# An expert-gather kernel: another buffer layout, an earlier chain for the first tile, ten buffers from gather 31

**Profile.** One profiled execution on the slowest core, in us unless ns is written; L12 is line 12 of the kernel. 1 busy time (PEld: TensorE's weight loads), 2 busy tenths in 40 slices (PEclk: granted clock), 3 DMA queues, 4 the chain that ended last, 5 costly groups with the idle time before them and its releaser, 6 DMA issues.

```text
span 974.2 us, 13809 instructions
## 1 busy us (share of the span) xinstructions
PE 738.4 (76%) x4618; PEld 381.0 (39%) x4618; DVE 591.3 (61%) x1472; ACT 384.4 (39%) x1175; POOL 298.8 (31%) x317
## 2 busy tenths in 40 slices
PE   6999989989897967764856765866865856766664
PEld 4777767577564523311411311412411411211121
DVE  2121453564547788588577767777766766754454
ACT  2141533232235454546644334335334334333344
POOL 3100010203232533343343434333433343333330
PEclk9999999999998976866685755755755855555555
DMA  9932229638999799999999999999999999999993
GB/s 335 305 104 87 87 87 286 253 137 318 394 423 354 284 424 427 425 427 427 424 427 425 428 425 428 425 427 423 428 425 427 426 428 427 425 428 427 426 426 160
DMA packets 67675, 347.44 MB, mean 357 GB/s; under 512 B 8931, under 2 KB 14150, under 8 KB 30726
## 3 DMA queue, kind: packets, MB, share of 16 engines
q0 software_dynamic: 42352, 306.16, 75.5%
q1 hardware_dynamic: 25120, 40.34, 12.3%
q10 hardware_dynamic: 134, 0.08, 0.0%
HBM read 344.03 MB, written 3.54 MB: 357 GB/s over the span
## 4 chain that ended last, share of the span: by engine, by line
DMA 46%; PE 32%; DVE 9%; issue 7%; ACT 6%; ACTq 0%; DVEq 0%; POOL 0%; POOLq 0%
DMA uv<-in_peer_uv,idx 45%; PE ps L676 10%; PE ps L1101 5%; PE ps L1113 2%; DVE uv L2003 2%; PE ps L1025 2%; PE ps L1078 2%; PE ps L668 1%; PE ps L767 1%; ACT acts L1419 1%; ACT wz L1422 1%; ACT h L1457 1%; ACT acts L1411 1%; PE ps L786 1%; ACT L1411 1%
## 5 line engine op out<-in xcount | busy, mean ns | idle before, releaser
L2003 DVE CUSTOM_DVE_ANT_0 uv<-ps,uv 128x1024 f32<-128x1024 f32 x288 | 350.1, 1222 | 197.5 <-DMA uv<-in_peer_uv,idx 172.6
L637 POOL DMA_INDIRECT uv<-in_peer_uv,idx x288 | 276.2, 959 | 468.8 <-PE ps L1101 403.9
L1101 PE MATMUL ps<-uv,wz 128*32 128x256 f32 x2304 | 265.3, 547 | 200.5 <-ACT wz L1422 199.7
L1411 ACT ACTIVATE acts<-dots 128x1 f32<-128x1 f32 x288 | 58.2, 202 | 378.2 <-DVE dots L2003 377.9
L1101 PEld LDWEIGHTS ps<-uv,wz 128*32 128x32 f32 x2304 | 53.8, 129 | 381.1 <-ACT wz L1422 357.9
L676 PE MATMUL ps<-hT,ring 128*128 128x256 f32 (+2 forms) x512 | 123.0, 399 | 0.0
L676 PEld LDWEIGHTS ps<-hT,ring 128*128 128x128 f32 x512 | 96.1, 190 | 22.6 <-issue 1.0
L1422 ACT ACTIVATE wz<-cst,acts 128x32 f32<-128x32 f32 x288 | 92.5, 321 | 9.4
L1419 ACT ACTIVATE acts<-acts,wT 128x1 f32<-128x1 f32 x288 | 84.8, 295 | 9.3
L1078 PE MATMUL ps<-hla,e 128*128 128x512 f32 x160 | 78.2, 580 | 11.0 <-DVE dots L2003 11.0
L1078 PE MATMUL ps<-hlb,e 128*128 128x512 f32 x128 | 74.4, 680 | 0.0
(11 more groups left out here) (340 smaller groups left out, 741.6 us busy)
## 6 DMA issues: line engine op xcount, KB each, us to landing
ring<-in_w_in SPq DMA_DIRECT2D x8, 2048.0 KB, 8.2
uv<-in_peer_uv,idx POOLq DMA_INDIRECT x288, 20.2
ring<-in_w_out SPq DMA_DIRECT2D x2, 2048.0 KB, 8.1
tslot<-in_w_out SPq DMA_DIRECT2D x2, 2048.0 KB, 19.5
tslot<-in_w_branch_a SPq DMA_DIRECT2D x2, 1024.0 KB, 10.6
tslot<-in_w_branch_b SPq DMA_DIRECT2D x1, 2048.0 KB, 17.5
tslot<-in_w_peer_q SPq DMA_DIRECT2D x1, 2048.0 KB, 8.2
ring<-in_w_peer_q SPq DMA_DIRECT2D x1, 2048.0 KB, 10.2
```

The lines of the kernel that those rows point to most:

```text
L637: pool.indirect_dma_start(uv[s][:, :], None, peer_uv, bass.IndirectOffsetOnAxis(ap=idx[:, u, at:at + 1], axis=0)).then_inc(uv_landed[s], 16)
L1101: ins = pe.matmul(ps[32 * c:32 * c + 32, bank, c0:c0 + 256], wz[q % NS], uv[s][:, D + 256 * c:D + 256 * c + 256], start=opens, stop=True, ...
L1411: act.activation(acts[:, 0, s:s + 1], dots[:, s:s + 1], ACT.Gelu).then_inc(gelu_done, 1)
L2003: dve.tensor_tensor_reduce(u, rows, u, 1.0, 0.0, ALU.mult, ALU.add, dots[:, s:s + 1]).then_inc(dotted, 1)
```

**Old kernel.**

- time, median of 3: 974.69 us (974.17 to 978.77)
- profiled execution: 976.88 us, its span 974.2 us
- PE busy: 738.4 us (76%)
- DVE busy: 591.3 us (61%)
- ACT busy: 384.4 us (39%)
- POOL busy: 298.8 us (31%)
- chain that ended last: DMA 46%, PE 32%, DVE 9%, issue 7%, ACT 6%
- mean granted TensorE clock: 0.749

**Reference program.**

```python
m = sigmoid(gate_a) * (ya @ w_branch_a) + sigmoid(gate_b) * (yb @ w_branch_b)
x = x + m @ w_out
h = rms_norm(x, g_norm_ffn)
q = (h @ w_q).reshape(T, 8, 2, 64)
s = einsum('thcd,hcnd->thcn', q, sub_keys)
sv, si = top_k(s, 16)
cand = sv[:, :, 0, :, None] + sv[:, :, 1, None, :]
fv, fpos = top_k(cand, 16)                 # expert numbers eidx from si and fpos
wts = softmax(fv)
act = gelu(einsum('thkd,td->thk', u[eidx], h))
out = einsum('thk,thkd->td', wts * act, v[eidx])
```

**Modification.**

- The four buffers of the first gathers lie in ring slots 1 and 2, where the columns of the second gate's weights were, and not in tslot 2 and ring slot 1. Tslot 2 keeps the second half of w_out (`wo1`), which so is no longer loaded twice; only its first half (`wo0b`) is reloaded, into tslot 0. `hlb` and buffers 4 to 6 move as well.
- The second gates are computed in the order 0 to 7; gather 0 waits for gate 3, gather 2 for gate 7.
- The output quarters are taken in the order 2, 3, 0, 1 of their columns.
- Tile A's chain (wA, tA, pq1, ps1, routing, la1) stands one gather earlier, and some merges one earlier.
- The quarters of tile B's output product run whole behind combines 21, 22, 23 and 24, where they ran in halves behind 22 to 29; VectorE drains them in steps 28, 29, 29 and 31, on a semaphore of their own.
- Ten buffers are used from gather 31, where it was 34.

```diff
--- before.py
+++ after.py
@@ -104,7 +104,7 @@
     return np.concatenate([c[k] for k in CST] + [e8], 1)
 
 
-SECOND_GATES = (4, 5, 6, 7, 0, 1, 2, 3)
+SECOND_GATES = (0, 1, 2, 3, 4, 5, 6, 7)
 
 
 def psum_jobs():
@@ -146,7 +146,7 @@
 RING = 3
 UNITS = [("kv", 0, None), ("q", 1, None), ("vb", 2, None), ("gb", 0, "kv2"), ("qkb", 1, "qc3"), ("ga0", 2, "vbT3"),
          ("ga1", 0, "gb3"), ("gr0", 1, "qb1"), ("gr1", 2, "ga3"), ("wa", 3, "pvB"), ("wb", 4, "pvB"), ("wo0", 0, "ga7"),
-         ("wo1", 5, "o2"), ("wq0", 6, "o1"), ("wq1", 0, "woC"), ("wo0b", 2, "gr7"), ("wo1b", 3, "za7")]
+         ("wo1", 5, "o2"), ("wq0", 6, "o1"), ("wq1", 0, "woC"), ("wo0b", 3, "za7")]
 SLOT_OF = {n: s for n, s, _ in UNITS}
 
 NS = 8
@@ -156,14 +156,14 @@
 NQ = N_UNITS * GROUPS
 SUM_AT = {C: ((4, 0),) * 4, A: ((6, 0), (6, 256), (7, 0), (7, 256)), B: ((4, 0), (4, 256), (5, 0), (6, 0))}
 NB = 10
-EARLY, WIDER = 16, 34
+EARLY, WIDER = 16, 31
 
 
 def slot_of(q):
 
     if q < EARLY:
         return q % 4
-    return (8, 9, 0, 1, 2, 3)[(q - EARLY) % 6] if q < WIDER else (4, 5, 6, 7, 8, 9, 0, 1, 2, 3)[(q - WIDER) % NB]
+    return (8, 9, 0, 1, 2, 3)[(q - EARLY) % 6] if q < WIDER else (4, 5, 6, 7, 1, 2, 3, 8, 9, 0)[(q - WIDER) % NB]
 
 
 USES = [sum(slot_of(p) == slot_of(q) for p in range(q + 1)) for q in range(NQ)]
@@ -186,13 +186,15 @@
 SPREAD_OF = [sum(p <= q for p in SPREADS) - 1 for q in range(NQ)]
 
 
+QUARTER = (2, 3, 0, 1)
+
 HALF_ROUTE = (((0, 1, 2, 3), (4, 5, 6, 7), (8, 9, 10, 11), (12,)),
               ((0, 1), (2, 3), (4, 5), (6, 7), (8, 9), (10,), (11,), (12,)))
-ROUTE_FROM = (22, 30, 38)
+ROUTE_FROM = (21, 30, 38)
 FIRST_ROUTE = {ROUTE_FROM[w] + i: (w, steps) for w in range(2) for i, steps in enumerate(HALF_ROUTE[w])}
 
 
-QUARTER_AT = (15, 16, 18, 20)
+QUARTER_AT = (14, 15, 17, 19)
 NORM_AT, HIGH_AT, LOW_AT = (27, 56), (28, 66), (30, 74)
 
 
@@ -227,14 +229,15 @@
 
 WORK = []
 MERGES = [f"z{_s}{_m}" for _s in "ab" for _m in range(KT)]
-MERGE_AT = (-1, -1, 0, 1, 2, 3, 3, 4, 5, 6, 7, 7, 8, 9, 10, 10)
+MERGE_AT = (-1, -1, 0, 1, 2, 3, 3, 4, 5, 5, 6, 7, 7, 8, 9, 9)
 for _i, _z in enumerate(MERGES):
     WORK += [(_z, "v", MERGE_AT[_i], MERGE_AT[_i] + 2, (5, 6, 7, 2)[_i % 4])]
-WORK += [("wA0", "v", 13, 14, 5), ("wA1", "v", 14, 15, 6), ("wA2", "v", 16, 17, 7), ("wA3", "v", 18, 19, 5),
-         ("tA0", "a", 15, 16, 2), ("tA1", "a", 16, 17, 2), ("tA2", "a", 18, 19, 6), ("tA3", "a", 19, 20, 2),
-         ("pq1", "a", 20, 21, 3), ("ps1", "a", 21, 21, 7), ("la1", "v", 25, 25, 2), ("lb1", "v", 37, 37, 5)]
-for _i, _b in enumerate((6, 5, 6, 7)):
-    WORK += [(f"wB{_i}", "v", 23 + 2 * _i, (25, 27, 29, 31)[_i], _b)]
+WORK += [("wA0", "v", 12, 13, 5), ("wA1", "v", 13, 14, 6), ("wA2", "v", 15, 16, 7), ("wA3", "v", 17, 18, 5),
+         ("tA0", "a", 14, 15, 2), ("tA1", "a", 15, 16, 2), ("tA2", "a", 17, 18, 6), ("tA3", "a", 18, 19, 2),
+         ("pq1", "a", 19, 20, 3), ("ps1", "a", 20, 20, 7), ("la1", "v", 24, 24, 2), ("lb1", "v", 37, 37, 5)]
+SECOND_PIECES = ((21, 21), (22, 22), (23, 23), (24, 24))
+for _i, (_b, _drain) in enumerate(zip((6, 5, 3, 7), (28, 29, 29, 31))):
+    WORK += [(f"wB{_i}", "b", SECOND_PIECES[_i][1], _drain, _b)]
 WORK += [("hB0", "a", 57, 57, 5), ("hB1", "a", 58, 58, 4), ("pq2", "a", 33, 34, 5), ("ps2", "a", 35, 36, 5),
          ("fq0", "a", 36, 37, 4)]
 for _n in range(2, N_UNITS):
@@ -245,14 +248,16 @@
 WORK += [(f"fq{_i}", "a", FULL_AT[_i] + 4, FULL_AT[_i] + 5, 7) for _i in range(1, 4)] + [("fq4", "a", NQ, NQ, 7)]
 WORK.sort(key=lambda w: w[2])
 WORK_AT = {w[0]: i for i, w in enumerate(WORK)}
-WORK_DRAINS = {e: [w[0] for w in WORK if w[1] == e] for e in "va"}
-WORK_ORDINAL = {n: i + 1 for e in "va" for i, n in enumerate(WORK_DRAINS[e])}
+WORK_DRAINS = {e: [w[0] for w in WORK if w[1] == e] for e in "vab"}
+WORK_ORDINAL = {n: i + 1 for e in "vab" for i, n in enumerate(WORK_DRAINS[e])}
 
 
 def pieces_of(job, last):
 
     if job == "pq1":
-        return 16, 18, 19, 20
+        return 15, 17, 18, 19
+    if job[:2] == "wB":
+        return SECOND_PIECES[int(job[2])]
     if job == "wA1":
         return last, last
     return (last - 1, last) if job[0] == "w" or job[:2] == "pq" else (last,)
@@ -362,9 +367,9 @@
         tslots = [nc.alloc_sbuf_tensor_at(f"tslot{i}", [P, 4096], F32, offset=t) for i, t in enumerate(t_at)]
         wz = [wz_all[:, s, :] for s in range(NS)]
         (uv0, uv1), _ = place(ring_at + 16384, ("uv0", [P, 2 * D]), ("uv1", [P, 2 * D]))
-        (uv2, uv3), _ = place(t_at[2], ("uv2", [P, 2 * D]), ("uv3", [P, 2 * D]))
-        (hlb, uv4), _ = place(ring_at + 32768, ("hlb", [P, 2, D], F32R), ("uv4", [P, 2 * D]))
-        (uv5, uv6), _ = place(t_at[0], ("uv5", [P, 2 * D]), ("uv6", [P, 2 * D]))
+        (uv2, uv3), _ = place(ring_at + 32768, ("uv2", [P, 2 * D]), ("uv3", [P, 2 * D]))
+        (hlb, uv4), _ = place(t_at[0], ("hlb", [P, 2, D], F32R), ("uv4", [P, 2 * D]))
+        (uv5, uv6), _ = place(t_at[2], ("uv5", [P, 2 * D]), ("uv6", [P, 2 * D]))
         (uv7,), _ = place(mt_at, ("uv7", [P, 2 * D]))
         (h2, hla), _ = place(t_at[1], ("h2", [P, 2, D]), ("hla", [P, 2, D], F32R))
         (uv8,), _ = place(yat_at, ("uv8", [P, 2 * D]))
@@ -372,7 +377,7 @@
         (gffn,), at = place(marks["s0"] + 4096, ("gffn", [P, D]))
         assert at <= marks["st"]
         hl = (hla, hlb)
-        uv = (uv2, uv3, uv0, uv1, uv4, uv5, uv6, uv7, uv8, uv9)
+        uv = (uv0, uv1, uv2, uv3, uv4, uv5, uv6, uv7, uv8, uv9)
         xq = (h2[:, 0, :].rearrange("p (q e) -> p q e", q=4), h2[:, 1, :].rearrange("p (q e) -> p q e", q=4),
               xqc[:, :].rearrange("p (q e) -> p q e", q=1))
         eps = stat[:, 3, 0:1]
@@ -426,7 +431,8 @@
         fv_ready, w_exp, routed = sem("fv_ready"), sem("w_exp"), sem("routed")
         listed, weights_listed = sem("listed"), sem("weights_listed")
         work_filled = sem("work_filled")
-        work_drained = {"v": sem("work_drained_v"), "a": sem("work_drained_a")}
+        work_drained = {"v": sem("work_drained_v"), "a": sem("work_drained_a"),
+                        "b": sem("second_tile_drained")}
         spread, dotted, gelu_done, factored, wz_ready, combined = (sem(k) for k in (
             "spread", "dotted", "gelu_done", "factored", "wz_ready", "combined"))
         xq_ready, acc_read = sem("xq_ready"), sem("acc_read")
@@ -616,10 +622,10 @@
                     pool.wait_ge(listed, lists_made(u))
                 if q == 0:
 
-                    pool.wait_ge(filled, AT["woC"] + 1)
+                    pool.wait_ge(filled, AT["gr3"] + 1)
                 if q == 2:
 
-                    pool.wait_ge(filled, AT["gr3"] + 1)
+                    pool.wait_ge(filled, AT["gr7"] + 1)
                 if q == EARLY:
 
                     pool.wait_ge(work_filled, WORK_AT["zb7"] + 1)
@@ -1032,10 +1038,11 @@
                 if part == 0:
                     unit_ready(pe, "wq0")
                 work_need(pe, f"tA{part}")
-                for k in (2 * part, 2 * part + 1):
+                k0 = 2 * QUARTER[part]
+                for k in (k0, k0 + 1):
                     for hh in range(2):
                         ins = pe.matmul(bank[:, hh * P:hh * P + P], w[:, k, hh * P:hh * P + P],
-                                        hT[:, k, COL[A]:COL[A] + P], start=(k == 0 and hh == 0), stop=True,
+                                        hT[:, k, COL[A]:COL[A] + P], start=(part == 0 and k == k0 and hh == 0), stop=True,
                                         skip_group_check=True)
                 return ins
 
@@ -1105,7 +1112,8 @@
 
             def out_quarter(out, t, i, part):
 
-                unit = f"wo{i // 2}b"
+                i = QUARTER[i]
+                unit = ("wo0b", "wo1")[i // 2]
                 unit_ready(pe, unit)
                 w = slot(unit, KT)
                 for k in range(4 * part, 4 * part + 4):
@@ -1127,7 +1135,7 @@
 
                 work_need(pe, f"wA{i}")
                 for m in range(2):
-                    c0 = 256 * i + m * P
+                    c0 = 256 * QUARTER[i] + m * P
                     ins = pe.transpose(out[:, m * P:m * P + P], x[:, A, c0:c0 + P], ident)
                 return ins
 
@@ -1390,7 +1398,8 @@
             def quarter_squares(i):
 
                 work_need(act, f"wA{i}")
-                cols = slice(256 * i, 256 * i + 256)
+                c0 = 256 * QUARTER[i]
+                cols = slice(c0, c0 + 256)
                 act.activation(h2[:, A, cols], x[:, A, cols], ACT.Square, scale=D ** -0.5,
                                accum_out=fst[:, A, 1, i:i + 1]).then_inc(quarter_ssq, 1)
 
@@ -1431,7 +1440,7 @@
                 bank = work_take(act, job)
                 if job[0] == "t":
                     for m in range(2):
-                        k = 2 * n + m
+                        k = 2 * QUARTER[n] + m
                         ins = act.activation(hT[:, k, COL[A]:COL[A] + P], bank[:, m * P:m * P + P], ACT.Copy,
                                              scale=gT[:, 8 + k:9 + k])
```

(5 more changed lines are left out.)

**Predicted.** From about 345 us gathers bound the kernel, DMA engines full at 428 GB/s. Scores at 293 us, gather 31 at 313, plus 7.4 gives 320.4 against 327.2: 6.8 us gained, 968 us predicted, range 963.5 to 973.5.

**Outcome.** The kernel needs nearly the same time, 0.30% less.

The changed kernel takes 973.12 us (median, 971.34 to 974.88), the kernel before, measured beside it, 976.24 us (973.35 to 979.04). The ratio is 0.9970, 95% interval 0.9962 to 0.9978: 0.3% faster, 3.1 us by the medians, where 6.8 us were forecast. The profiled execution took 974.26 us.

What follows compares the result with a forecast made beforehand.

Steps and rivals of the forecast that it cites:

- The cause of the gain: Gather 34 waits for tile B's last output product, at 327.18 us; asking it after combine 24, not 29, brings gathers forward.
- when the first full-rate gather goes out: Gather 31 at about 313 us, three more gathers 7.4 us: 320.4 against 327.2, a gain of 6.8 us.
- Idle time of TensorE that was to be removed: Before tile A's scores: some TensorE idle time goes (2.6 us in 265 to 280 alone), helping scores leave at 293, not 296.85.
- The stretch behind the scores: From scores at 293 us: combines and spread about 3.6 us, four quarters 15.4, list's product 1; gather 31 at about 313.
- Routing hidden beneath the quarters: VectorE's routing chain, ending 13 us behind the scores before the change, hides beneath the combines, quarters and list's product.
- The lead kept to the end: The 6.8 us gained before the full gather stream stays to the kernel's end, because the DMA queue is full after it.
- The other side: Whole quarters between combines 21 and 24 stall six buffers; gather 31 near 322 us, 2.2 us later, 977 us; slower 0.06.

**Why the prediction was right in kind and wrong in size.**

**The cause of the gain.** The prediction said that packing the four quarters of tile B's output product behind combines 21 to 24 brings the full stream of gathers forward. That is shown, and the packing is the main cause of the 0.3%. With the new memory places and orders alone the ratio to before is 0.9997, with tile A's chain one gather earlier as well 0.9999, and with the packed quarters too 0.9965 (0.9952 to 0.9978) even where ten buffers open only at gather 34 as before, so the opening at 31 adds nothing measurable. The packing fills waits: between tile A's scores and its list TensorE waited 5.2 us for the gathers' weights in the kernel before, and 1.5 us in the changed kernel. The packing was not tried without the other two parts, so whether it needs them is open. The whole change has 0.9970 (0.9962 to 0.9978), 3.1 us by the medians. The hole in the DMA rate at 325 to 330 us, 62 GB/s before, is full at 428 after.

**The step that failed: when the first full-rate gather goes out.** The sum gave 6.8 us: scores at 293 us, 20 us of TensorE's work behind them, gather 31 at 313 us, and 7.4 us for three more gathers. Measured from each trace's own gather 0, the full stream was to begin at 99.9 us (313 + 7.4 less 220.44); it began at 103.6 us, in the changed kernel's trace and alike in that of a kernel which differs from it only from gather 55 on, and at 106.7 before. So 3.1 us were gained of 6.8, as in the medians. That the two agree so well is partly luck: the traces of four kernels with the old last quarters, whose times are alike within 0.1%, have 104.9, 105.8, 106.7 and 107.4. Two terms were mis-sized:

- *Idle time of TensorE that was to be removed, 2.1 us too much.* The scores were to leave 72.6 us after gather 0, from 76.4: one gather's work, 1.5 us, and 2.3 us of idle. They left at 74.7. The earlier chain gave 1.7 us; the removed 2 MB reload gave 0.05 us, as the kernel with the new places and orders alone shows (76.36 us). The prediction had said itself that the reload fell where TensorE was busy, and then booked idle time for it; at 195 to 220 us, where its bytes went, the DMA engines had been busy only 0.38 of the time. The merges moved forward only shifted time about: gather 14 went out 45.2 us after gather 0 (before 42.6), and gather 26 at 74.1 in both.
- *The stretch behind the scores, 1.5 us too little.* It took 21.5 us from the scores' drain to gather 31. The quarters (15.3 us by their starts, against 15.4) and the combines with the spread (3.5 against 3.6) were sized well. Left out were 1.4 us in which TensorE waits for the weight of gather 21, which ScalarE makes behind the scores' drain, and 0.9 us from the last matmul to the issue. The list's product took 0.5 us, and not 1. After the wait the granted clock over 295 to 300 us was 0.66, a mix of 1.2 and 2.4 GHz, and the first quarter took 4.73 us where the others took 3.72. The Trainium skill (TensorE: Matmul & The Clock Gate, Part 1) says that a clock gate sets the array's clock by how busy the engine has been recently. The 0.66 behind the wait fits that, but the wait alone does not decide it: in the kernel before, TensorE was likewise busy without a break from 285 us on and then waited the same 1.46 us, and the granted clock over 297 to 301 us was 1.00.

**Routing hidden beneath the quarters: right, with little room.** In the changed kernel VectorE has the list's values ready at 308.1 us, and TensorE comes to the list at 310.5. With half of tile B's output product left out, some 7.6 us of matmuls, TensorE waits 2.30 us just ahead of the list, for a weight whose dot product VectorE takes behind routing, and gather 31 gains only 2.9 us. Routing was the next limit some two to three microseconds below.

**The lead kept to the end: right, but for up to some two microseconds in single executions.** From the moment of the full stream to the issue of the last gather six of the eight traces took 616.9 to 617.6 us, of both schedules alike, so a lead into the stream is a lead at its end. The other two took 619.5 (the changed kernel) and 619.0 us (half of the output product left out). In the changed kernel's trace the DMA engines fell to 283 GB/s at 410 to 415 us, and 3.5 us of DMA time were lost at 405 to 425. It looked like the missing gain. But with ScalarE's mean square and table loads at gather 55 cut, that stretch ran at 426 to 429 GB/s and the kernel took the same time, 0.9968 of before; with ten buffers from gather 34 it ran at 423 to 431 with nothing cut, at 0.9965. Three of the eight traces have such a hole, one of them of a kernel with the old last quarters, whose hole of 2.2 us of DMA time cost next to nothing (617.6); how often the timed runs have one is not known. That the changed kernel's costs less than its 3.5 us is seen in the trace itself: from the changed kernel's gather 0 to its last, 723.05 us, against 721.19 with the cut, 1.9 us.

**The other side,** that six buffers would run dry sooner under whole quarters, did happen: the DMA rate over 300 to 310 us fell to 280 GB/s, from 396 before. But the scores came earlier all the same, and gather 31 was not at 322 us but at 315.5, so it cost less than the packing brought.

**What to carry to other kernels.**

When the end is a saturated stream, take the gain from the moment at which the stream becomes full, and count that moment from an event of the same trace that the change doesn't touch: the 1.2 us that gather 0 was earlier here are scatter. Even so counted, the moment scatters from trace to trace: two traces of the changed schedule agreed to 0.1 us, two of the old one to 0.7, and a kernel that was no faster in the timed runs had it 1.8 us earlier, in an execution that was itself 2.1 us below its median. So a lead of under 2 us in one trace is settled by timed runs alone. Sum the path to it piece by piece, with the waits that stand between the matmuls today and the issue behind the last one; and book no idle time as removed unless the wait that ends it is what the change takes away. A hole in a single trace is a candidate and not a cause until a timed run without it is faster.

**What the hardware showed that was not expected.**

A gather lands in 16 parts, and in the full stream these drift apart. By the trace's landing events the first and the last part of one gather were 3.0 us apart near gather 56 of the kernel before, 5.5 us near 144, 8.0 us near 216 and 10.3 us near 280. At the end of the stream the rate runs out slowly, as the late parts are still landing; the windows of the kernel before:

```profile
948.00:952.00 4.00, 2.69 (x18) 0.70 (x10) 2.12 (x4) 1.23 (x5) 0.00 (x0) 0.50 1.02 423
952.00:956.00 4.00, 2.99 (x18) 0.91 (x18) 1.90 (x4) 1.23 (x5) 0.00 (x0) 0.50 0.98 405
956.00:958.00 2.00, 0.46 (x8) 0.13 (x8) 0.90 (x2) 1.00 (x4) 0.00 (x0) 0.50 0.67 283
958.00:960.00 2.00, 2.00 (x10) 0.57 (x9) 1.23 (x2) 0.78 (x5) 0.00 (x0) 0.50 0.45 188
```
In the changed kernel the spread was 1.0 to 1.4 us near gather 72, just behind its hole at 405 to 425 us, and 6.2 near 216. The three traces with such a hole reach about 8 us near gather 280, the five without 9.6 to 10.3. So the hole seems to let the late parts catch up, which fits its costing 1.9 us and not 3.5; no run tested that alone. The Trainium skill (DMA: Bandwidth & Descriptors, Two DMAs through the same engine are not ordered) says that nothing orders DMAs across the 16 engines, and the growing spread agrees.
